# A delta-rule kernel: a finished head's norm spread over more half-steps, and two chains' products issued at six points in place of three

### What does this kernel compute?

```python
proj = jnp.einsum('bsd,de->bse', h, w_in)            # before: rmsnorm of x
qkv = jax.nn.silu(causal_dwconv(dn_qkv, dn_conv_w))
...
T = A + jnp.eye(CHUNK)                               # A: strict lower part of (k beta) k^T, decayed
u = lax.linalg.triangular_solve(T, v_beta, ...)
w = lax.linalg.triangular_solve(T, k_beta * jnp.exp(gc)[..., None], ...)
def step(state, xs):
    v_new = u_i - w_i @ state
    o_i = (q_i * jnp.exp(gc_i)) @ state + attn_i @ v_new
    state = state * jnp.exp(g_last) + (k_i * jnp.exp(g_last - gc_i)).T @ v_new
...
y_dn = o * lax.rsqrt(jnp.mean(o * o, axis=-1, keepdims=True) + EPS) * dn_norm_w * silu(z)
out = rmsnorm(x + concatenate([y_lru, y_dn]) @ w_out, final_norm_w)
```

### What does the change do?

The order of issue changes on three engines; no instruction is added, dropped or altered. On ScalarE the root of a finished head goes from half-step 1 to 2, and its scaling from 2 to 4. On VectorE the reciprocal goes from half-step 2 to 3. On TensorE the younger chain's read, solve and carry each come one fill after the older chain's, where the two stood side by side; of the older chain's products and the fills, none changes places with another.

```diff
@@ ScalarE, beside(s, k)
-                    if k == 1 and s > 1:
+                    if k == 2 and s > 1:
                         own_norm(s - 2)
-                    if k == 2 and s > 1:
+                    if k == 4 and s > 1:
                         own_scale(s - 2)
                     if k == 2 and more:
                         level64(s + 1)
@@ VectorE, beside(s, k)
-                    if k == 2 and s > 1:
+                    if k == 3 and s > 1:
                         own_out(s - 2)
                     if k == 3 and more:
                         level64(s + 1)
@@ TensorE, the steps
                     for i in range(HALF_NC):
                         if s > 0:
                             read(s - 1, HALF_NC + i)
+                        fill(s, 6 * i)
                         if s < NH and i > 0:
                             read(s, i)
-                        fill(s, 6 * i)
                         fill(s, 6 * i + 1)
                         if s > 0:
                             solve(s - 1, HALF_NC + i)
+                        fill(s, 6 * i + 2)
                         if s < NH:
                             solve(s, i)
-                        fill(s, 6 * i + 2)
                         fill(s, 6 * i + 3)
                         if s > 0:
                             carry(s - 1, HALF_NC + i)
+                        fill(s, 6 * i + 4)
                         if s < NH:
                             carry(s, i)
-                        fill(s, 6 * i + 4)
                         fill(s, 6 * i + 5)
```

### What does the profiler show before the change?

How to read it: one execution, slowest core, us unless ns; L and a number is a source line. 1 busy time by engine, 2 the same in 40 slices (tenths; PEclk the granted TensorE clock), 3 DMA queues, 4 the chain that set the end, 5 groups by cost and what they waited for, 6 DMA issues and landing times.

```text
span 603.4 us, 8680 instructions; the slowest of 8 cores (594.6 to 603.4 us)
## 1 busy us (share of the span) xinstructions
PE 537.3 (89%) x3266; PEld 414.3 (69%) x3266; DVE 397.5 (66%) x685; ACT 326.1 (54%) x532; POOL 266.2 (44%) x221
## 2 busy tenths in 40 slices
PE   2669999989999979998999998999989989898994
PEld 1235777778788768775777666777777777676763
DVE  1897478748878999677999959534535435444432
ACT  3633456545664571676777746353453544546652
POOL 0765343242435267898888844430101101103562
PEclk9779999989999999999999989799999999999998
DMA  8502336415452503403121010103112121302530
GB/s 207 195 0 71 105 108 181 136 50 183 158 182 73 193 36 65 134 31 117 40 73 53 1 43 21 31 34 87 45 42 61 35 78 51 106 1 70 175 105 35
DMA packets 38601, 51.49 MB, mean 85 GB/s; under 512 B 25568, under 2 KB 27040, under 8 KB 38560
## 3 DMA queue, kind: packets, MB, share of 16 engines
q1 hardware_dynamic: 38560, 50.94, 27.8%
HBM read 47.22 MB, written 3.70 MB: 84 GB/s over the span
## 4 chain that ended last, share of the span: by engine, by line
PE 51%; DVE 16%; POOL 10%; ACT 8%; DMA 7%; issue 6%; SPq 1%; DVEq 0%; ACTq 0%; POOLq 0%
PE pp L1562 15%; PE pp L1584 9%; POOL w_lo L625 6%; PE pair L1600 4%; PE pp L1710 3%; PE pair L1664 3%; DMA w_raw<-in_w_q 3%; DVE work L1110 3%; ACT w_hi L731 3%; PE pair L1791 3%; DVE work L1174 2%; PE pair L1931 2%; PE pair L1913 2%; DMA work<-in_w_q 2%; DMA keys<-in_wab 2%
## 5 line engine op out<-in xcount | busy, mean ns | idle before, releaser
L625 POOL TENSOR_TENSOR w_lo<-w_raw,w_hi 128x1024 fp32r<-128x1024 f32 x28 | 68.0, 2428 | 177.7 <-ACT w_hi L731 177.7
L1562 PE MATMUL pp<-hT_hi,w_hi 128*128 128x512 f32 x256 | 105.8, 413 | 7.8 <-DVE hT_lo L1118 3.7
L1562 PE MATMUL pp<-hT_hi,w_lo 128*128 128x512 f32 x256 | 101.0, 394 | 0.0
L1562 PE MATMUL pp<-hT_lo,w_hi 128*128 128x512 f32 x256 | 100.6, 393 | 0.0
L1562 PEld LDWEIGHTS pp<-hT_hi,w_hi 128*128 128x128 f32 x256 | 48.4, 189 | 28.0 <-issue 7.9
L1331 DVE SCALAR_TENSOR_TENSOR work<-work,eglast,pair 128x128 f32<-128x128 f32 x48 | 15.9, 343 | 76.4 <-PE pair L1938 76.4
L1584 PE MATMUL pp<-hT_hi,w_hi 128*128 128x512 f32 x128 | 55.6, 434 | 3.3 <-DVE work L1174 2.1
L1562 PEld LDWEIGHTS pp<-hT_lo,w_hi 128*128 128x128 f32 x256 | 48.5, 190 | 10.8 <-issue 1.7
L1562 PEld LDWEIGHTS pp<-hT_hi,w_lo 128*128 128x128 f32 x256 | 48.5, 190 | 10.3
L1584 PE MATMUL pp<-hT_hi,w_lo 128*128 128x512 f32 x128 | 54.6, 426 | 0.0
L731 ACT ACTIVATE w_hi<-w_raw 128x1024 fp32r<-128x1024 f32 x36 | 37.9, 1053 | 28.8 <-PE pp L1562 14.4
(11 more groups left out here) (255 smaller groups left out, 1295.2 us busy)
## 6 DMA issues: line engine op xcount, KB each, us to landing
grams<-in_xT SPq DMA_DIRECT2D x8, 512.0 KB, 12.4
w_raw<-in_w_k SPq DMA_DIRECT2D x8, 512.0 KB, 4.7
w_raw<-in_w_z SPq DMA_DIRECT2D x8, 512.0 KB, 4.1
work<-in_w_z SPq DMA_DIRECT2D x8, 512.0 KB, 3.9
work<-gc_rows SPq DMA_DIRECT2D x8, 512.0 KB, 5.1
w_raw<-in_w_x SPq DMA_DIRECT2D x8, 512.0 KB, 4.2
w_raw<-in_w_v SPq DMA_DIRECT2D x8, 512.0 KB, 3.7
w_raw<-in_w_o SPq DMA_DIRECT2D x8, 512.0 KB, 3.6
```

The lines of the kernel that those rows point to most:

```text
L625: nc.gpsimd.tensor_tensor(w_lo[buf][:], w_raw[RAWS[unit][0]][:], w_hi[buf][:].bitcast(F32), ALU.subtract).then_inc(lo_split[buf], 1)
L1562: mm = nc.tensor.matmul(dst[:, cols], w[buf][:, d * P:(d + 1) * P], h[:, d, cols], start=(r == 0), stop=(r == PASSES * KT - 1))
```

### What were the times without the change?

| | before |
|---|---|
| median of three runs | 601.28 us |
| profiled execution, its own time | 605.05 us |
| its span on the slowest core | 603.4 us |
| TensorE matmul busy | 537.3 us (89%) |
| VectorE busy | 397.5 us (66%) |
| ScalarE busy | 326.1 us (54%) |
| GpSimd busy | 266.2 us (44%) |
| 425 to 450 us: TensorE, VectorE, ScalarE busy | 22.89, 11.84, 11.45 us |

### Faster or slower?

Faster: a run takes 0.99% less time than it did.

| | before | after |
|---|---|---|
| median | 602.44 us (20 runs, 600.91 to 606.28) | 597.40 us (20 runs) |
| ratio after/before, 95% interval | | 0.9901 [0.9883, 0.9920] |
| span of the slowest core in the profile | 603.4 us | 596.7 us |

The change is faster by about 6 us (0.0099 x 602.44). Each median is over all 20 runs; two of those after (603.39 and 647.0 us) fell in a slower state of the chip and are left out of the ratio. The page of the kernel after shows the busy share and the work of each engine about as before.

The account below looks back on a forecast made before the run. TensorE was taken to bound the stretch from about 375 to 590 us, so only its pauses could be won: 3.5 + 4 + 1 - 2 = 6.5 us. Forecast 595.0 us, between 591.5 and 600.5 us.

Parts of the forecast that it names:

- The scaling: Second 64-level product's wait for ScalarE's copy (3.4 us, five steps) and a few tenths at the carries go: about 4 us.
- The read behind its fill: Younger chain's read waits 3.9 us in six steps for its first state; fill 6 ahead of it wins about 3.5 us.
- The forecast's way to a slower outcome: VectorE's order late; older read and transposes wait 0.7 us longer in eight steps: about 606 us; slower by over 0.5%: 0.09.
- The solves: TensorE's pauses at the solves, 2.5 us, shrink by 1 us.
- That breaking up pairs costs next to nothing: On TensorE, a product alone gives the array to the next projection after 0.14 us, so splitting pairs costs next to nothing.
- The give-back: 2 us lost: transposes wait 0.15 us longer; older read at step's start has one projection matmul behind the carry, not four.

### Why was the prediction right?

It said 595.0 us from 601.28, 6.3 us less, and faster by over half a per cent. Measured were 597.40 against 602.44 us, a ratio of 0.9901 [0.9883, 0.9920], about 6 us less. The direction, the place and the size of the gain in the time were right. Underneath, some terms were off, two were missing, and these errors partly cancelled.

**The main cause: TensorE, which bounds this stage, waits less for ScalarE and VectorE.** On a core whose granted clock stayed at 1.00, the distance from the first 64-level product of the inverse (L1745) to the last read of the state chains (L1913) went from 203.04 to 194.98 us, 8.1 us less, with the same work in it. TensorE's wait for the 64-level copy (3.4 us in five steps) ended, and that for the younger chain's first state fell from 3.9 us to one pause of 1.4. With that pause removed as well, by one edit outside the change, the stage lost 9.5 us.

**The scaling (put at 4 us, undersized).** The finished head's scaling stood ahead of the 64-level copy in ScalarE's fixed order and itself waited 2.44 us. With the scaling alone moved two half-steps later, three steps that have a norm in them took 26.2 us for 27.3 each, the next one 24.4 for 25.6, a step without a norm was unchanged, and the stage lost 5.7 us; the kernel took 599.59 us against 604.00, ratio 0.9944 [0.9912, 0.9977]. The profile's idle times show about 4 us less net, nearer the forecast; matmul ends are modelled there, which may be why, but no run shows it. One small cost was not foreseen: the output's transpose waits for the scaling 0.6 us more (1.5 for 0.9). Moving root and reciprocal as well shortened no step further.

**The read behind its fill (put at 3.5 us, given the scaling 2.8).** With the norm moved and the younger read put behind a fill, five steps took 0.6 to 0.7 us less each than with the norm alone, the first took 0.3 us more, and the stage 2.8 us less. But the prediction added this term to the other as if it stood alone, and that step failed. With only the products split and the norm left, the kernel took 608.09 us against 604.00, ratio 1.0082 [1.0050, 1.0114]: slower. The copy stood behind the scaling, the scaling waited for the reciprocal, and the reciprocal stands in VectorE's order behind a right side that comes from the same younger read. So TensorE reached the 64-level product sooner and waited 8.2 us there in place of 3.4; steps with a norm took 27.4 us, no less than before. The forecast's way to a slower outcome also went through VectorE's fixed order, but put the loss at the older read and the transposes and not at this product (and its terms, 8 x 0.7 us on 601.28, give 606.9 us and not 606).

**The solves (put at 1 us).** Their wait went from 2.5 to 2.0 us; with the read alone split it was 2.7. Splitting solve and carry as well left four steps, from the second on, at 25.4 and 25.6 us. Over the whole stage the two kernels, with the pause below removed, differ by 2.8 us, and 1.6 us of that is what a short stretch at half clock cost elsewhere: it lies behind the last 64-level product on all eight cores without the split and on none with it. That leaves 1.2 us, as an estimate. That breaking up pairs costs next to nothing is borne out: from the second step on none got longer by it.

**The give-back (put at 2 us, mostly not there).** The older read at a step's start waited 3.2 us in place of 1.4, 1.8 us more, as forecast. But with solve and carry left in pairs that wait was 1.2 us and the steps were just as long, so in the stage it was paid back elsewhere. The transposes waited 3.6 us in place of 3.3 wherever root and reciprocal had moved, and 3.3 with the scaling alone: 0.3 us, where 0.15 us a step was forecast. Read behind a fill, solves and give-back together were put at 2.5 us; without the pause below they gave 3.8 (9.5 less 5.7).

**Missing: a collision between VectorE and GpSimd.** Before the change ScalarE's split of an output weight stood behind the waiting root, and GpSimd's 2.4 us subtraction, which follows from it, began 2.1 us behind VectorE's first edge operation. Both have two inputs in SBUF. With the root a half-step later the split no longer stood behind it, and the subtraction began 2.0 us ahead of the edge operation in the kernels with products in pairs, 0.7 us ahead in the whole change. Each time the edge operation ended with the subtraction: 0.35 us for 0.22 in the first, 1.68 for 0.22 in the second, where the first state came late and TensorE stood for 1.40 us. The forecast counted the root's move as free. With ScalarE's and GpSimd's split of that weight one half-step later, behind the root again, the pause was gone and the step took 23.8 us for 25.2; the kernel took 594.48 us, ratio 0.9850 [0.9784, 0.9916], beside 598.19 us, 0.9906 [0.9866, 0.9947], for the change itself. The intervals overlap.

**Missing: the clock.** After that 1.40 us pause the granted clock fell to 0.50 (1.2 GHz) for some 7 us on four of eight cores in one run and three of eight in another, and such a core's distance from the first to the last read was 195.5 to 195.8 us in place of 193.1. None of the traced kernels without that pause has a fall there. Why some cores keep their clock through the same pause stays open. The slowest core had a second stretch in each run, at the last 64-level product, and took 198.7 and 198.9 us; this second one doesn't need the 1.40 us pause, since the kernel before has it too, on two of eight cores, at 2 us each. A third core before had a low stretch that began ahead of the stage. What the clock took from the change's 8.1 us is only known in part: averaged over the eight cores of the two traces the stage lost 7.2 us, and the metric takes the slowest core, whose stage starts up to 9 us later than that of another in the same run (378.1 to 387.5 us before), which one trace of each kernel can't average out.

So the predicted total came close partly by luck: too small a gain (6.5 us for 9.5) met a pause of 1.4 us and a loss to the clock that it had left out.

### What carries over to other kernels?

Before adding up two waits that a change removes, follow each back to what it waits on: where both hang on the same earlier product, removing one may only make the other longer, and here half of a good change was a slowdown. In an engine with a fixed order, move first the operation that waits and that nobody needs soon; here one scaling, two half-steps later, gave 5.7 us of stage. Moving a waiting operation also lets what stood behind it start earlier: here a root moved by one half-step set a subtraction on another engine 4 us earlier against VectorE's work. Look for what now falls beside each other, and read the stage core by core, since the slowest core lost 5.6 us of it to the clock. And choose as marker an instruction that the edit does not move: the first read, which was moved, overstated the gain by 0.8 us.

### What did the runs show of the hardware?

A granted clock of 0.50 for 3.4 or 6.8 us came behind pauses that were much shorter. TensorE stood 1.40 us and then, on some cores, ran at 0.50 for 6.8 us. Windows of the changed kernel, core 7 (microseconds; PE, PEld, DVE, ACT, POOL busy; granted clock; DMA):

```profile
508.00:509.00 1.00, 0.56 (x3) 0.13 (x1) 0.90 (x5) 0.04 (x1) 0.33 (x1) 1.00 0.05 9
509.00:510.00 1.00, 0.04 (x1) 0.04 (x1) 1.00 (x3) 0.96 (x3) 0.00 (x0) 1.00 0.25 40
510.00:511.00 1.00, 1.00 (x4) 0.86 (x5) 0.68 (x3) 1.00 (x1) 0.00 (x0) 0.69 0.35 75
511.00:512.00 1.00, 1.00 (x7) 0.72 (x6) 0.49 (x1) 0.96 (x3) 0.00 (x0) 0.50 0.83 232
...
516.00:517.00 1.00, 1.00 (x4) 0.79 (x3) 0.96 (x3) 0.00 (x0) 0.00 (x0) 0.50 0.00 0
517.00:518.00 1.00, 1.00 (x6) 0.61 (x5) 0.95 (x4) 0.84 (x2) 0.00 (x0) 0.90 0.00 0
```

This stretch cost 2.4 to 2.7 us of the stage (195.5 to 195.8 against 193.1), one of 6.8 us in the kernel before cost about 2 us; the shorter kind, of 3.4 us, cost 1.6 us (197.8 on a core of the kernel with the scaling alone moved, 196.2 on its core without one).

The length of a pause did not decide. In the kernel with only the products split, the first of four pauses of 1.53 to 1.55 us was followed by a fall on all eight cores and the fourth on none; in the changed kernel one of 1.28 us in the first steps was followed by none. At the last 64-level product, a pause of 0.52 us was followed by a fall on two of eight cores before the change, and on seven or eight with the scaling, the norm, or norm and read moved. What else enters is open.

VectorE and GpSimd got in each other's way only in some operations. While GpSimd's subtraction ran, VectorE's copies out of PSUM took their usual 0.40 to 0.42 us; an operation of a few elements whose two tensor inputs are in SBUF was held until the subtraction ended, 1.68 us where the subtraction had begun 0.7 us ahead of it and 0.35 us where it had begun 2.0 us ahead, in place of 0.22. The Trainium skill, page "SBUF — State Buffer", section "SBUF: two separate sides", says that the pair of ports that the two share is an exclusive lock for a whole instruction, which a VectorE operation with two SBUF inputs and a GpSimd operation that reads SBUF both want. The traces agree with it, by those durations.
